# The combine of an expert's rows as three bf16 products instead of one fp32 product

## The diff under test

`eout` becomes three bf16 parts whose sum is the fp32 row: the high part is the fp32 value rounded to bf16, the middle part the rounded rest, the low part what is then left. ACT makes the high part (its copy now writes bf16 and raises `out_high`), and DVE makes the rest in fp32, the middle part and the low part, in three instructions that each wait for the one before; the last raises `out_done`. They stand at the end of DVE's turn. `hotT` is stored as bf16 (0 and 1 are exact). Each fp32 product of `combine` becomes three bf16 products that add up in the same bank. The rest is held where `glu` lies.

```diff
-        eout = mix_flat[:, 0:512]
-        hotT = mix_flat[:, 512:512 + 2 * TOK].rearrange("p (b t) -> p b t", b=2)
+        eout = mix_flat[:, 0:768].bitcast(BF16).rearrange("p (r f) -> p r f", r=3)
+        hotT = mix_flat[:, 768:768 + TOK].bitcast(BF16).rearrange("p (b t) -> p b t", b=2)
+        eout_rest = glu[:, :, :].rearrange("p q f -> p (q f)")
...
                 if c < 2:
-                    for h in range(2):
-                        half = slice(BLOCK * h, BLOCK * (h + 1))
-                        last = pe.matmul(banks[h][:, :], hotT[half, buffer, c * P:(c + 1) * P], eout[half, :],
-                                         start=True, stop=True)
+                    for r in range(3):
                         for h in range(2):
                             half = slice(BLOCK * h, BLOCK * (h + 1))
+                            last = pe.matmul(banks[h][:, :], hotT[half, buffer, c * P:(c + 1) * P], eout[half, r, :],
+                                             start=(r == 0), stop=(r == 2))
+                else:
+                    for r in range(3):
+                        for q in range(4):
+                            for h in range(2):
+                                half = slice(BLOCK * h, BLOCK * (h + 1))
+                                last = pe.matmul(banks[h][32 * q:32 * q + SAMPLES, 0:P], hotT[half, buffer, SEQ:TOK],
+                                                 eout[half, r, q * P:(q + 1) * P], start=(r == 0), stop=(r == 2))
...
                 dve.wait_ge(sem("comb_read"), n * 3 + 4)
+                dve.wait_ge(sem("out_high"), n + 1)
+                TT(eout_rest, bank[4][:, :], eout[:, 0, :], ALU.subtract).then_inc(sem("out_parts"), 1)
+                dve.wait_ge(sem("out_parts"), n * 2 + 1)
+                dve.tensor_copy(eout[:, 1, :], eout_rest).then_inc(sem("out_parts"), 1)
+                dve.wait_ge(sem("out_parts"), n * 2 + 2)
+                TT(eout[:, 2, :], eout_rest, eout[:, 1, :], ALU.subtract).then_inc(sem("out_done"), 1)
...
-                act.copy(eout, bank[4][:, :]).then_inc(sem("out_done"), 1)
+                act.copy(eout[:, 0, :], bank[4][:, :]).then_inc(sem("out_high"), 1)
...
+            act.wait_ge(sem("ple_done"), 3)
             act.nop().then_inc(sem("out_done"), 1)
```

More of the change, by code:

```diff
@@ L256, in build @@
         mix_flat = mixT[:, :, :].rearrange("p k n -> p (k n)")
-        eout = mix_flat[:, 0:512]
-        hotT = mix_flat[:, 512:512 + 2 * TOK].rearrange("p (b t) -> p b t", b=2)
-        combine_in = mix_flat[:, 0:512 + 2 * TOK]
+        eout = mix_flat[:, 0:768].bitcast(BF16).rearrange("p (r f) -> p r f", r=3)
+        hotT = mix_flat[:, 768:768 + TOK].bitcast(BF16).rearrange("p (b t) -> p b t", b=2)
+        combine_in = mix_flat[:, 0:768 + TOK]
+        eout_rest = glu[:, :, :].rearrange("p q f -> p (q f)")
         embedded_rows = mix_flat[:, 1088:1088 + D]
@@ L836, in combine @@
                 if c < 2:
-                    for h in range(2):
-                        half = slice(BLOCK * h, BLOCK * (h + 1))
-                        last = pe.matmul(banks[h][:, :], hotT[half, buffer, c * P:(c + 1) * P], eout[half, :],
-                                         start=True, stop=True)
-                else:
-                    for q in range(4):
+                    for r in range(3):
                         for h in range(2):
                             half = slice(BLOCK * h, BLOCK * (h + 1))
-                            last = pe.matmul(banks[h][32 * q:32 * q + SAMPLES, 0:P], hotT[half, buffer, SEQ:TOK],
-                                             eout[half, q * P:(q + 1) * P], start=True, stop=True)
+                            last = pe.matmul(banks[h][:, :], hotT[half, buffer, c * P:(c + 1) * P], eout[half, r, :],
[7 more added lines that the diff above has]
+                                                 eout[half, r, q * P:(q + 1) * P], start=(r == 0), stop=(r == 2))
                 last.then_inc(sem("comb_ps"), 1)
```

## The program it belongs to

```python
def moe(xf, w_router, b_router, w1, b1, w2, b2):
    logits = xf @ w_router + b_router
    top_v, top_e = lax.top_k(logits, 4)          # 4 of 32 experts
    gates = softmax(top_v)
    ...
    # per block of tokens of one expert e:
    h = xf[toks] @ w1[e] + b1[e]                 # 1024 -> 2048
    glu = minimum(h[:, ::2], 7); lin = clip(h[:, 1::2], -7, 7)
    a = glu * sigmoid(1.702 * glu) * (lin + 1)
    out = a @ w2[e] + b2[e]                      # 1024 -> 1024
    return zeros.at[toks].add(out * gate)
```

## The kernel as it stood

| what | value |
|---|---|
| median of 3 runs | 1130.09 us (1129.15 to 1131.09) |
| the profiled execution: time / span | 1129.04 us / 1127.2 us |
| granted clock of TensorE, mean | 0.996 |
| PE / DVE / ACT / POOL busy, share of the span | 98% / 37% / 15% / 7% |
| DMA | 440.97 MB, mean 391 GB/s, about 428 GB/s through the experts |

### One profiled run, no edit

One profiled execution on the slowest core, in us unless ns is written; L12 is line 12 of the kernel. 1 busy time (PEld: TensorE's weight loads), 2 busy tenths in 40 slices (PEclk: granted clock), 3 DMA queues, 4 the chain that ended last, 5 costly groups with the idle time before them and its releaser, 6 DMA issues.

```text
span 1127.2 us, 14783 instructions
## 1 busy us (share of the span) xinstructions
PE 1109.0 (98%) x5704; PEld 431.4 (38%) x5704; DVE 413.4 (37%) x876; ACT 165.4 (15%) x309; POOL 75.3 (7%) x100
## 2 busy tenths in 40 slices
PE   8999999999999999999999999999999999999998
PEld 5788433333333333333333333333333333333344
DVE  0557583333333333333333333333333333232255
ACT  1423141001000110001000100010001000100043
POOL 0735610000000000000000000000000000000000
PEclk9999999999999999999999999999999999999999
DMA  9985779999999999999999999999999999999961
GB/s 319 273 335 215 251 288 372 424 428 428 428 429 428 428 430 428 428 428 428 428 428 428 430 428 430 428 428 428 428 428 429 428 428 428 429 428 428 428 278 39
DMA packets 47839, 440.97 MB, mean 391 GB/s; under 512 B 10526, under 2 KB 11802, under 8 KB 22881
## 3 DMA queue, kind: packets, MB, share of 16 engines
q1 hardware_dynamic: 46633, 437.47, 93.6%
q0 software_dynamic: 896, 2.66, 0.7%
q10 hardware_dynamic: 288, 0.56, 0.1%
HBM read 437.13 MB, written 3.77 MB: 391 GB/s over the span
## 4 chain that ended last, share of the span: by engine, by line
PE 87%; DMA 10%; DVE 2%; issue 0%; ACT 0%; SPq 0%; DVEq 0%
PE bank L878 35%; PE bank L920 18%; DMA ring<-in_w_mlp 9%; PE bank L817 7%; PE bank L511 7%; PE bank L839 6%; PE bank L993 2%; PE bank L681 2%; PE bank L852 2%; PE bank L902 2%; PE bank L865 1%; PE bank L909 1%; PE bank L845 1%; DMA ring<-in_w_in 1%; PE bank L831 1%
## 5 line engine op out<-in xcount | busy, mean ns | idle before, releaser
L878 PE MATMUL bank<-ring,proj 128*64 128x512 f32 x2048 | 469.0, 599 | 3.3 <-DMA ring<-in_w_mlp 3.3
L878 PEld LDWEIGHTS bank<-ring,proj 128*64 128x64 f32 x2048 | 135.6, 136 | 289.2 <-issue 252.1
L1384 DVE SCALAR_TENSOR_TENSOR xT<-bank,proj,xT 128x512 f32<-128x512 f32 x128 | 90.2, 746 | 385.8 <-PE bank L839 384.5
L920 PE MATMUL bank<-ring,wpool 128*64 128x512 f32 x1024 | 225.1, 592 | 0.0
L920 PEld LDWEIGHTS bank<-ring,wpool 128*64 128x64 f32 x1024 | 71.0, 136 | 130.1 <-issue 129.3
L1722 ACT ACTIVATE proj<-proj 128x256 f32<-128x256 f32 x64 | 26.7, 417 | 549.4 <-DVE proj L1411 549.4
L817 PE MATMUL bank<-xreg,proj 128*64 128x512 f32 (+1 forms) x396 | 95.4, 599 | 0.0
L511 PE MATMUL bank<-xT,ring 128*128 128x264 f32 x320 | 78.3, 405 | 0.4 <-DMA ring<-in_w_in 0.4
L839 PE MATMUL bank<-mixT 64*128 64x512 f32 x264 | 74.5, 641 | 1.6 <-ACT mixT L1730 0.9
L1411 DVE TENSOR_SCALAR proj<-bank 128x256 f32<-128x256 f32 x64 | 26.7, 417 | 121.8 <-PE bank L878 121.8
L511 PEld LDWEIGHTS bank<-xT,ring 128*128 128x128 f32 x320 | 63.3, 200 | 13.2 <-issue 1.2
(11 more groups left out here) (335 smaller groups left out, 636.0 us busy)
## 6 DMA issues: line engine op xcount, KB each, us to landing
ring<-in_w_mlp SPq DMA_DIRECT2D x192, 2048.0 KB, 23.0
ring<-in_w_in SPq DMA_DIRECT2D x10, 1024.0 KB, 11.7
ring<-in_w_out SPq DMA_DIRECT2D x4, 1024.0 KB, 8.9
ring<-in_w_ple_gate SPq DMA_DIRECT2D x4, 1024.0 KB, 28.1
xreg<-in_x_prompt SPq DMA_DIRECT2D x4, 512.0 KB, 4.9
ring<-q_row SPq DMA_DIRECT2D x1, 2048.0 KB, 7.9
ring<-k_row SPq DMA_DIRECT2D x1, 2048.0 KB, 7.1
out<-ring POOLq DMA_DIRECT2D x1, 2048.0 KB, 15.8
```

The lines of the kernel that those rows point to most:

```text
L878: last = pe.matmul(bank[q][BLOCK * t:BLOCK * (t + 1), :], xgT[:, k % 4, k // 4, :], ring[:, s, col:col + 512], start=False, stop=(k == KD ...
L920: last = pe.matmul(bank[4][BLOCK * h:BLOCK * (h + 1), :], aT[:, m, BLOCK * t:BLOCK * (t + 1)], w[:, k % 2, 512 * h:512 * h + 512], start=F ...
L1384: ins = STT(total[:, c, s], ins_bank[h][:, :], gate_table[:, c, bass.ds(n, 1)], total[:, c, s], ALU.mult, ALU.add)
```

## Timing with the edit

Run time stayed within half a per cent, up by 0.23%.

The changed kernel takes 1130.47 us (median of 20 runs, 1128.07 to 1134.62), the kernel before 1128.55 us (20 runs, 1126.11 to 1131.50). The ratio is 1.0023, with an interval of 1.0014 to 1.0033: **0.23% slower, about 2.6 us**, where +2.5 us was forecast. The ratio is taken over all runs; the two medians alone lie 1.92 us apart. In absolute terms 1132.6 us was forecast: of the 2.1 us by which that is too much, 1.5 are the kernel before, whose median of 20 runs lies that far under the median of 3 that the forecast started from.

What follows compares the result with a forecast made beforehand. DMA was taken to bound the loop, leaving PE 0.155 us a turn free. Loop 0, first turn -0.28, tail +1.42 and clock +1.4 gave +2.5 us on 1130.09, so 1132.6 us, range 1130.4 to 1136.5.

Steps and rivals of the forecast that it cites:

- The bound: Loop over the experts: bound by DMA, so a PE turn may grow by 0.155 us at no cost.
- Rival 3: PE's wait ahead of `combine(0)`: turn longer by more than 0.155 us, the loop pays the excess; centre 1135.5, chance 0.29.
- Rival 4: Loop: PE bounds it after all and its turn shrinks; 1129.3 us at most, chance 0.06.
- The wait ahead of `combine(0)`: Each turn, from ACT's copy to the combine: three dependent DVE instructions make `combine(0)` start 0.66 us later.
- The combines: PE, each turn: `combine(0)` and `combine(1)` save 0.275 us each, `combine(2)` unchanged; with the wait, +0.11 us a turn.
- The late turns: End of the loop: only one or two turns with waits for weights instead of five.
- about 1073.8: Sign of being wrong: the last L920 block lying elsewhere than at about 1073.8.
- The first turn: First turn, DMA waiting for slots: the shorter `combine(0)` frees them 0.28 us earlier, -0.28 us.
- The tail: Behind the last turn: chain to the combine +1.97 us, large combines give back 2 x 0.275; +1.42 us.
- The clock: Behind the last turn: PE's gap of 2.85 us lets the clock fall to 0.50 for 3.42 us, +1.4 us; likelier than not.
- The sum: Whole kernel: loop 0, first turn -0.28, tail +1.42, clock +1.4; +2.5 us, 1132.6 us, 0.22% slower.
- rival 1: Wait hidden in the loop and the clock holds behind it: +1.1 us, 1131.2, no measurable change; chance 0.28.

Runs made afterwards that it cites:

- products_alone: Changed kernel without the three DVE instructions, all three bf16 products reading the high part and ACT alone raising `out_done`; ratio 0.9995 against the kernel before.
- wait_alone: Kernel before, with fp32 rows and combine, but `out_done` raised only after three DVE instructions that write to unused places; ratio 1.0188 against the kernel before.
- longer_wait: Changed kernel with one more DVE instruction of 192 columns ahead of `out_done`; ratio 1.0081 against the kernel before.
- before_embedding_first: Kernel before, with the embedding input's transposes and the embedding's second half moved ahead of PE's wait for the last rows; ratio 1.0005.
- gap_filled: Changed kernel with eight unused bf16 products of 512 columns ahead of PE's wait for the last rows; ratio 1.0005 against the kernel before.
- two_parts: Changed kernel with two bf16 parts, the rest written as bf16 by one DVE instruction, low part left out; ratio 0.9994 against the kernel before.
- embedding_first: Changed kernel with the embedding input's transposes and the embedding's second half ahead of PE's wait for the last rows; ratio 1.0010 against the kernel before.

## Afterwards

### Why the prediction was right, and where not

**The bound.** Right. DMA sets the loop: `products_alone` made PE's turn 0.69 us shorter for nothing, `wait_alone` and `longer_wait` made it longer and paid the excess over the edge, 28.63 us a turn where 28.46 + 0.155 = 28.615 was forecast. DMA's own pace is the same in all fourteen profiles, whatever PE does: from the 21st of the 192 weight loads of 2 MB to the last it takes 836.96 to 837.98 us between landings, which is 29.4 us for the six loads of a turn. Rival 3 fell: the changed kernel needs 28.43 us. Rival 4, that PE bounds the loop, falls with `products_alone`.

**The wait ahead of `combine(0)`.** Right: 0.66 us forecast, 0.67 measured (0.66 in `wait_alone`), each of its pieces within 0.01 us. The price of the low part, which was taken from an instruction that reads PSUM, holds for one that reads SBUF (0.70 us).

**The combines.** Right in direction, wrong in size. I took 0.785 us for six records, from start to the next piece; they take 0.75, against 1.06 of before. For `combine(2)` I took no change; it takes 0.28 instead of 0.36 us. The step that failed is the drain of 0.14 us behind three bf16 pairs (0.75 - 0.645 = 0.105 us was measured, just under the lower bound) and the price of the small records (0.28 us, under the lower bound of 0.31): with 0.31 + 0.31 + 0.08 = 0.70 us back, not 0.55, the turn changes by -0.03, not by **+0.11 us**. It didn't show in the time, since both lie under the edge; it would have, had the turn lain on the other side.

Why the small records are cheap, their start times in the traces show. Each has 64 rows and 8 weight columns and streams 128 columns, and the eight records of a part lie in eight different places of the array (two halves of its rows, four quarters of its columns). These eight start 3 to 4 ns apart, and the next part starts 56 ns behind the one before it: 3 x 56 = 168 ns. In fp32 there are two groups of eight, with 7 ns between records and 112 ns between groups: 224 ns. A pair of bf16 records with 512 columns takes 0.215 us, four times 54 ns. So the time of a group is that of its 128 streamed columns, however many records stand in it. The floor of about 25 ns between small matmuls, by the Trainium skill (TensorE: Matmul & The Clock Gate, section Back-to-back issue gap), isn't borne out between the records of such a group; the 0.05 of rival 3 that rested on it went with it.

**The late turns.** I forecast one or two instead of the five waits of before; there are 7 to 9 late turns (before 6). This followed from the wrong sign of the turn: PE isn't slower than before, so it catches up with DMA as early. The last block at "about 1073.8" missed too: it starts at 1076.6 in the profile of the result, and at 1072.6 and 1071.9 in the other two of the changed kernel. As a sign of being wrong it was too sharp for one execution, since the part ahead of the experts alone moves it by some 3.5 us (first block 183.9 to 187.4).

**The first turn.** The step as forecast is half borne out. `before_embedding_first` has the same first turn as the kernel before, and its clock stood at 1.00 there, as in the profile of the changed kernel. PE behind the second unit, first changed and then unchanged:

```profile
173.10 0.82 PE L841 MATMUL bank<-mixT 64*128 64x512 bf16 x6 [2.68 <-DVE xT L1387]
172.98 1.13 PE L839 MATMUL bank<-mixT 64*128 64x512 f32 x4 [2.37 <-DVE xT L1383]
```

Counted from the start of the experts (164.18 and 164.07 us), the first load of weights behind the standstill is issued after 4.56 us instead of 4.86, 0.30 us earlier, as forecast. But `combine(1)` starts after 8.92 us instead of 8.91: PE waits there for DVE's sums, 0.31 us longer than with the unchanged combines, and what `combine(0)` gave is gone. The slots behind it can come earlier only by what `combine(1)` itself gives. What of this reaches the end can't be seen. Over the three kernels with the unchanged combines the loop takes 886.94, 887.71 and 888.50 us, over the five profiles that hold the whole change 887.30 to 889.18; this scatter hides a quarter of a microsecond. It is left open.

**The tail.** Right: +1.97 us on the chain (measured 1.98), +1.42 us in all (measured 1.29 in `gap_filled`, the missing 0.13 being the combines' larger gain).

**The clock.** The mechanism was right, the likelihood too (the clock fell in all three profiles), and the size was off in two of them: one stretch of 3.42 us at 0.50, **1.4 us**, was forecast; the profiles show 3.41, 6.83 and 10.24 us, at 1.44, 2.95 and 4.16 us. A filled gap takes it all away. The page TensorE: Matmul & The Clock Gate of the Trainium skill, Part 1, has the low clock as the default, which activity releases; the rows agree as far as the idle 2.86 us go, and the 1.03 us of `gap_filled`, the 0.88 us of the earlier trace rows and the 1.67 us of `two_parts` brought no fall. What decides whether a stretch is 3.41 us or three times that is not shown.

**The sum.** 1.29 us of chain and 1.4 to 4.2 us of clock make +2.7 to +5.5 us in single executions; the timed runs say +2.6 us (1.6 to 3.7), +5.2 and +2.6 us. The changed kernel's first 20 runs spread over 6.6 us, those of before over 5.4. By the mean granted clocks the changed kernel is at 0.50 for 3.8 us more of a run than the kernel before. At half the clock a piece takes up to twice as long (six records 1.39 us instead of 0.75), so by an estimate from these numbers the clock costs up to 1.9 us in the mean, not much more than the one stretch that was forecast; and the means of all these runs, 1131.41 and 1128.60 us, lie 2.8 us apart. That +2.6 met +2.5 so closely is still partly luck: a turn that was +0.11 us on paper and -0.03 us in fact made no difference, and the forecast's -0.28 us of the first turn isn't shown. With the clock out of it (`gap_filled`, +0.05%) the case of rival 1 is what remains.

### What to carry to other kernels

Two engines near each other in length make a loop with an edge: count the slack of the faster one (here 0.17 us a turn of PE beside DMA), and price a change by what it leaves over that, for gains as for losses. A chain that is free inside a loop is paid in full where the loop ends, and here an idle stretch on PE of 2.9 us cost the clock besides: in single executions as much again as the chain or three times that. A cheap piece of work put into the gap, even one that computes nothing, got the clock's part back; a piece longer than the gap, or one that opened a new gap behind it, gave the gain away again.

### What the runs showed of the hardware

- The same 2.86 us idle on PE was followed by 3.41, 6.83 or 10.24 us at 0.50 (1.2 GHz) in three executions of one program, beginning once behind the first combine (1083.43, combine at 1082.46) and twice ahead of it. In `embedding_first` the fall came behind 1.65 us of waiting; behind the 1.27 us of `before_embedding_first` and the 1.67 us of `two_parts` none was seen. So the length of the idle stretch alone doesn't tell whether the clock falls.
- Products of 64 rows in two halves of the array: six bf16 records with 512 columns take 0.75 us and four fp32 ones 1.06 us, so that two fp32 products side by side cost 0.31 us more than the six bf16 products that stand for them. Records of 64 rows by 8 columns in eight places of the array start 3 to 4 ns apart; groups of eight follow each other in 56 ns (bf16) and 112 ns (fp32), at 128 streamed columns.
- A bf16 part costs 0.49 us a turn of PE: each large combine goes from 0.82 to 0.61 us on the timeline (six records to four), the small one from 0.35 to 0.29 us (24 to 16).
- PE was idle for 2.68 us ahead of `combine(1)` in the first turn of the changed kernel, and 2.37 us with the unchanged combines, without a fall of the clock behind either.
